# Casting most expert weights to bf16 copies in DRAM ahead of their use

### What is the reference?

```python
proj = x @ w_in[i]                                   # pool | q | k | v | gate_pool | gate_attn
pool_out = pool_mixer(u_pool, w_pool[i], pool_scale[i])
attn_out = stick_breaking_attention(q, k, v)         # 8 heads x 64, causal, log space
merged = gates[:, :, 0] * (pool_out @ w_pu[i]) + gates[:, :, 1] * (attn_out @ w_au[i])
x = layer_norm(DEEPNORM_ALPHA * x + merged @ w_o[i], ln1_g[i], ln1_b[i])
moe_out = hierarchical_moe(x, w_rg[i], b_rg[i], w_re[i], b_re[i], w_eg[i], w_eu[i], w_ed[i])
ple = jax.nn.sigmoid(x @ w_pg[i]) * (p[i] @ w_pp[i])
x = layer_norm(DEEPNORM_ALPHA * x + moe_out + ple, ln2_g[i], ln2_b[i])
```

### What does the change do?

The weights of 22 of the 32 experts (list `EARLY`: of experts 3 to 31, those with e % 4 other than 2), the weights of the merge and of the output projection, `w_pg`, `w_pp` and p are cast from DRAM to bf16 copies in DRAM by transfers on GpSimd's queue: the small ones and three experts' right behind the first loads, then one transfer for every third unit of attention. Later SyncE loads the copies over its hardware queue, with no cast. The other 10 experts and the overflow steps load as before. The host packs the weights, x and p so that each partition reads one long row, and the zero fill takes source pieces of 8 KB in place of 2 KB.

```diff
--- before.py
+++ after.py
+EARLY = [e for e in range(3, NEXP) if e % 4 != 2]
...
-    xT_d = din("xT", [D, S])
-    pT_d = din("pT", [256, S])
-    win_d = din("w_in", [D, 4096])
+    xT_d = din("xT", [4, 128, 4096])
+    pT_d = din("pT", [128, 2 * S])
+    win_d = din("w_in", [8, 128, 4096])
...
+    h_w = [nc.dram_tensor(n, [NEXP * 128, 4096], BF16).ap() for n in ("weg16", "weu16", "wed16")]
+    gin16_d = nc.dram_tensor("gin16", [4, 128, 4096], BF16).ap()
...
-        zt = R(176, 2, BF16)
+        zt = R(176, 8, BF16)
...
+        nLOAD = [sum((x in EARLY) == (e in EARLY) for x in range(e % 3, e + 1, 3)) for e in range(NEXP)]
...
         @block.sync
         def _(sp):
...
+            sp.wait_ge(d_cpu, 32)
+            sp.wait_ge(s_grp, NG)
+            sp.dma_start(out=flat(wpu_bf), in_=wpu16_d).then_inc(d_pu, 16)
+            sp.dma_start(out=flat(wau_bf), in_=wau16_d).then_inc(d_pu, 16)
...
+            def zeros(to, src, n, a, r):
+                sp.dma_start(out=to[:, a:a + r * n].rearrange("p (r n) -> p r n", n=n), in_=src[:, 0:n].unsqueeze(1).to_broadcast([128, r, n])).then_inc(d_z, 16)
...
+            sp.wait_ge(d_cgin, 64)
+            sp.wait_ge(s_o, NU)
+            for slot, j in ((0, 0), (1, 2), (2, 1), (3, 3)):
+                sp.dma_start(out=flat(gw[slot]), in_=gin16_d[j]).then_inc(d_gw[slot // 2], 16)
+            sp.wait_ge(d_cwo, 64)
+            sp.dma_start(out=flat(wo_bf), in_=wo16_d).then_inc(d_wo, 16)
+            sp.dma_start(out=flat(wpg_bf), in_=wpg16_d).then_inc(d_wpg, 16)
+
+            def load_gate(e):
+                sp.dma_start(out=flat(w_b[e % 3][0]), in_=h_w[0][e * 128:(e + 1) * 128, :]).then_inc(d_hgu[e % 3], 16)
...
                 if e + 3 < NEXP:
                     sp.wait_ge(s_tr, 2 * e + 1)
                     load_rows(e + 3)
+                    if e + 3 in EARLY:
+                        j = EARLY.index(e + 3) // 4
+                        sp.wait_ge(d_cexp[j], 16 * 3 * len(EARLY[4 * j:4 * j + 4]))
+                        sp.wait_ge(s_u, 4 * e + 2)
+                        load_gate(e + 3)
+                        load_up(e + 3)
                 sp.wait_ge(s_ya, nY[2 * e + 1])
                 sp.wait_ge(s_yd, nY[2 * e + 1])
                 sp.dma_start(out=ys_dram[e * CB:(e + 1) * CB, :].rearrange("(p q) n -> p q n", q=2), in_=y_b[e % 2]).then_inc(d_yb[e % 2], 16)
+                if e + 3 in EARLY:
+                    sp.wait_ge(s_dn, nDN[2 * e + 1])
+                    load_down(e + 3)
...
         @block.gpsimd
         def _(pool):
             def win_block(j):
-                pool.dma_start(out=wbf[j], in_=win_d[:, j * 512:(j + 1) * 512].rearrange("(k p) n -> p k n", p=128)).then_inc(d_wb[j], 16)
+                pool.dma_start(out=flat(wbf[j]), in_=win_d[j]).then_inc(d_wb[j], 16)
...
             win_block(3)
+
+            pool.dma_start(out=wpu16_d, in_=wpu_d).then_inc(d_cpu, 16)
+            pool.dma_start(out=wau16_d, in_=wau_d).then_inc(d_cpu, 16)
+            for j in range(4):
+                pool.dma_start(out=gin16_d[j], in_=win_d[4 + j]).then_inc(d_cgin, 16)
+            for (to, w_d) in ((wo16_d, wo_d), (wpg16_d, wpg_d), (wpp16_d, wpp_d), (pT16_d, pT_d)):
+                pool.dma_start(out=to, in_=w_d).then_inc(d_cwo, 16)
+            ncast = [0]
+
+            def cast_next():
+                n, m = ncast[0] // 3, ncast[0] % 3
+                if n < len(EARLY):
+                    rows = slice(EARLY[n] * 128, (EARLY[n] + 1) * 128)
+                    pool.dma_start(out=h_w[m][rows, :], in_=(weg_d, weu_d, wed_d)[m][rows, :]).then_inc(d_cexp[n // 4], 16)
+                    ncast[0] += 1
+
+            for n in range(9):
+                cast_next()
...
-            pool.dma_start(out=wpu_bf, in_=wpu_d.rearrange("(k p) n -> p k n", p=128)).then_inc(d_pu, 16)
-            pool.dma_start(out=wau_bf, in_=wau_d.rearrange("(k p) n -> p k n", p=128)).then_inc(d_pu, 16)
             for it in range(NU + 1):
...
                     mask_a(it - 1)
+                    if it % 3 == 0:
+                        cast_next()
...
-            pool.wait_ge(s_o, NU)
-            gate_block(0, 4).then_inc(d_gw[0], 16)
-            gate_block(1, 6).then_inc(d_gw[0], 16)
-            gate_block(2, 5).then_inc(d_gw[1], 16)
-            gate_block(3, 7).then_inc(d_gw[1], 16)
...
                 if base(s):
-                    if n + 3 < NEXP:
+                    if n + 3 < NEXP and n + 3 not in EARLY:
                         load_gate(n + 3)
                         load_up(n + 3)
                         pool.wait_ge(s_dn, nDN[s + 1])
```

More of the change, by code:

```diff
@@ L38 @@
 NTAB = T_P + 1
[L39 to L42, removed]
+ZX = NROW * D // 128
+ZY = NOV * CO * D // 128
+NZ = -(-(ZX // 4096) // 4) + (ZX % 4096 > 0) + 2 + (ZY % 2048 > 0)
 def build():
@@ L51, in build @@
     x_d = din("x", [S, D])
-    xT_d = din("xT", [D, S])
-    pT_d = din("pT", [256, S])
-    win_d = din("w_in", [D, 4096])
-    wpool_d = din("w_pool", [4, 128, 128])
+    xT_d = din("xT", [4, 128, 4096])
+    pT_d = din("pT", [128, 2 * S])
+    win_d = din("w_in", [8, 128, 4096])
+    wpool_d = din("w_pool", [128, 512])
     pscale_d = din("pscale", [128, 4])
-    wpu_d = din("w_pu", [512, D])
-    wau_d = din("w_au", [512, D])
-    wo_d = din("w_o", [D, D])
+    wpu_d = din("w_pu", [128, 4 * D])
+    wau_d = din("w_au", [128, 4 * D])
+    wo_d = din("w_o", [128, 8 * D])
     ln1g_d = din("ln1_g", [D])
@@ L66, in build @@
     wed_d = din("w_ed", [NEXP * 128, 4096])
-    wpg_d = din("w_pg", [D, D])
-    wpp_d = din("w_pp", [256, D])
+    wpg_d = din("w_pg", [128, 8 * D])
+    wpp_d = din("w_pp", [128, 2 * D])
     ln2g_d = din("ln2_g", [D])
@@ L75, in build @@
     ys_dram = nc.dram_tensor("ysorted", [NROW, D], F32).ap()
+    h_w = [nc.dram_tensor(n, [NEXP * 128, 4096], BF16).ap() for n in ("weg16", "weu16", "wed16")]
+    gin16_d = nc.dram_tensor("gin16", [4, 128, 4096], BF16).ap()
+    wpu16_d = nc.dram_tensor("wpu16", [128, 4 * D], BF16).ap()
+    wau16_d = nc.dram_tensor("wau16", [128, 4 * D], BF16).ap()
+    wo16_d = nc.dram_tensor("wo16", [128, 8 * D], BF16).ap()
+    wpg16_d = nc.dram_tensor("wpg16", [128, 8 * D], BF16).ap()
+    wpp16_d = nc.dram_tensor("wpp16", [128, 2 * D], BF16).ap()
+    pT16_d = nc.dram_tensor("pT16", [128, 2 * S], BF16).ap()
     acc_dram = nc.dram_tensor("accum", [S, D], F32).ap()
@@ L263, in build @@
         d_sc = sem("d_sc")
-        d_wg = [sem("d_wg%d" % j) for j in range(3)]
-        d_wu = [sem("d_wu%d" % j) for j in range(3)]
+        d_cpu = sem("d_cpu")
+        d_cgin = sem("d_cgin")
+        d_cwo = sem("d_cwo")
+        d_cexp = [sem("d_cexp%d" % j) for j in range(-(-len(EARLY) // 4))]
+        d_hgu = [sem("d_hgu%d" % j) for j in range(3)]
+        d_hd = [sem("d_hd%d" % j) for j in range(3)]
+        d_wgu = [sem("d_wgu%d" % j) for j in range(3)]
         d_wd = [sem("d_wd%d" % j) for j in range(3)]
@@ L348, in build, with flat @@
         GATES = [(pair, cc, tc) for pair in range(2) for cc in range(4) for tc in range(4)]
+        def flat(w):
+            return w.rearrange("p k n -> p (k n)")
         @block.sync
@@ L357, in _ @@
             sp.dma_start(out=br_bc, in_=br_d.partition_broadcast(128)).then_inc(d_misc, 16)
+            sp.wait_ge(d_cpu, 32)
+            sp.wait_ge(s_grp, NG)
+            sp.dma_start(out=flat(wpu_bf), in_=wpu16_d).then_inc(d_pu, 16)
+            sp.dma_start(out=flat(wau_bf), in_=wau16_d).then_inc(d_pu, 16)
             sp.wait_ge(s_zt, 1)
             zrows = xs_dram.rearrange("r d -> (r d)").rearrange("(p n) -> p n", p=128)
-            for (a, w) in ZCUT:
-                sp.dma_start(out=zrows[:, a:a + w].rearrange("p (r n) -> p r n", n=1024), in_=zt[:, 0:1024].unsqueeze(1).to_broadcast([128, w // 1024, 1024])).then_inc(d_z, 16)
@@ L364, in _ @@
[L364 to L367, removed]
-            sp.dma_start(out=tabs, in_=tab_d).then_inc(d_tab, 16)
+            orows = ys_dram[NEXP * CB:NROW, :].rearrange("r d -> (r d)").rearrange("(p n) -> p n", p=128)
+            zf = zt.bitcast(F32)
@@ new lines, in zeros @@
+            def zeros(to, src, n, a, r):
+                sp.dma_start(out=to[:, a:a + r * n].rearrange("p (r n) -> p r n", n=n), in_=src[:, 0:n].unsqueeze(1).to_broadcast([128, r, n])).then_inc(d_z, 16)
+            for a in range(0, ZX - ZX % 4096, 16384):
+                r = min(4, (ZX - a) // 4096)
+                zeros(zrows, zt, 4096, a, r)
+            if ZX % 4096:
+                zeros(zrows, zt, ZX % 4096, ZX - ZX % 4096, 1)
+            zeros(orows, zf, 2048, 0, 8)
+            zeros(orows, zf, 2048, 8 * 2048, ZY // 2048 - 8)
@@ new lines, in _ @@
+            if ZY % 2048:
+                zeros(orows, zf, ZY % 2048, ZY - ZY % 2048, 1)
+            sp.dma_start(out=tabs, in_=tab_d).then_inc(d_tab, 16)
+            sp.wait_ge(d_cgin, 64)
[5 more added lines that the diff above has]
+            sp.dma_start(out=flat(wpg_bf), in_=wpg16_d).then_inc(d_wpg, 16)
@@ L371, in _, with load_up, load_down @@
```

(62 more changed lines are left out.)

### Where does the old version spend its time?

The page is one execution under the profiler, slowest core; times in us unless marked ns, Lnnn a source line. Parts: engine busy times, 40 slices in busy tenths (PEclk is TensorE's granted clock), DMA queues, the critical chain, the costliest instruction groups (busy, mean ns, idle before and its releaser), DMA issues.

```text
span 2097.0 us, 30068 instructions; the slowest of 8 cores (2054.1 to 2097.0 us)
## 1 busy us (share of the span) xinstructions
PE 1447.4 (69%) x9587; PEld 823.1 (39%) x9587; DVE 608.1 (29%) x1130; ACT 740.5 (35%) x1131; POOL 619.2 (30%) x818
## 2 busy tenths in 40 slices
PE   4997667777774999757766016457677777676787
PEld 1432222222221444333334015345565555565533
DVE  0632222222221222455554401111122222122247
ACT  0338888888885222212222002111122222122212
POOL 4223332223331222412222372122322333233040
PEclk9998999999998999888887558778888888888889
DMA  9309910000003700531113689999999999999794
GB/s 149 41 1 298 342 49 1 1 0 1 1 1 49 113 1 1 113 90 61 61 61 81 177 191 187 182 195 182 183 191 178 191 182 184 187 179 190 213 322 176
DMA packets 92004, 262.47 MB, mean 125 GB/s; under 512 B 25040, under 2 KB 37712, under 8 KB 75728
## 3 DMA queue, kind: packets, MB, share of 16 engines
q0 software_dynamic: 58016, 162.23, 44.0%
q1 hardware_dynamic: 33840, 98.33, 13.6%
HBM read 491.28 MB, written 94.11 MB: 279 GB/s over the span
## 4 chain that ended last, share of the span: by engine, by line
PE 39%; DMA 25%; ACT 14%; DVE 8%; issue 7%; POOL 3%; another core or an unknown queue 2%; DVEq 0%; ACTq 0%; SPq 0%; POOLq 0%
DMA arena<-xsorted,arena 17%; PE ps L510 5%; ACT arena L694 5%; PE ps L633 5%; ACT arena L707 4%; ACT arena L699 4%; PE ps L607 4%; PE ps L617 4%; PE ps L440 4%; DMA arena<-x 3%; PE ps L513 3%; PE ps L554 3%; DMA arena<-w_eu,arena 2%; POOL xsorted L1259 1%
## 5 line engine op out<-in xcount | busy, mean ns | idle before, releaser
L590 PE MATMUL ps<-arena 72*128 72x72 bf16 x760 | 50.9, 227 | 299.0 <-DMA arena<-xsorted,arena 233.4
L468 PE MATMUL ps<-arena 128*128 128x512 bf16 (+3 forms) x320 | 114.1, 359 | 139.3 <-ACT arena L707 84.2
L866 DVE TENSOR_TENSOR arena<-arena 128x1024 bf16<-128x1024 bf16 (+7 forms) x176 | 94.5, 537 | 316.5 <-PE ps L471 310.5
L633 PE MATMUL ps<-arena 128*72 128x512 bf16 x760 | 182.0, 379 | 0.3 <-ACT arena L780 0.2
L765 ACT COPY arena<-ps 128x576 bf16<-128x576 bf16 (+1 forms) x63 | 38.6, 613 | 374.4 <-PE ps L590 374.4
L607 PE MATMUL ps<-arena 128*128 128x144 bf16 (+1 forms) x2016 | 170.6, 248 | 0.0
L590 PEld LDWEIGHTS ps<-arena 72*128 72x128 bf16 x760 | 43.0, 109 | 319.9 <-issue 312.6
L699 ACT ACTIVATE arena<-arena 128x128 bf16<-128x128 f32 (+2 forms) x192 | 155.1, 808 | 34.3 <-DVE arena L866 17.9
L617 PE MATMUL ps<-arena 128*128 128x144 bf16 (+1 forms) x2016 | 160.5, 239 | 7.1 <-DMA arena<-w_eu,arena 7.1
L707 ACT ACTIVATE arena<-ps 128x128 bf16<-128x128 f32 (+2 forms) x192 | 146.4, 762 | 29.0 <-PE ps L471 27.0
L694 ACT ACTIVATE arena<-ps 128x128 f32<-128x128 f32 (+2 forms) x192 | 147.8, 770 | 17.3 <-PE ps L453 16.8
(11 more groups left out here) (182 smaller groups left out, 2381.9 us busy)
## 6 DMA issues: line engine op xcount, KB each, us to landing
arena<-w_eg POOLq DMA_DIRECT2D x32, 1024.0 KB, 19.6
arena<-w_eu POOLq DMA_DIRECT2D x32, 1024.0 KB, 25.2
arena<-w_ed POOLq DMA_DIRECT2D x32, 1024.0 KB, 26.6
ysorted<-arena SPq DMA_DIRECT2D x32, 576.0 KB
xsorted<-arena SPq DMA_DIRECT2D x16, 1024.0 KB, 17.0
ysorted<-arena SPq DMA_DIRECT2D x7, 2048.0 KB, 23.3
arena<-xsorted SPq DMA_DIRECT2D x32, 288.0 KB
arena<-w_in POOLq DMA_DIRECT2D x8, 1024.0 KB, 30.1
```

The source lines that it names most:

```text
L468: pe.matmul(PBp[:, a:b], lhsT=triU, rhs=sp_u[:, a:b], start=True, stop=False)
L633: ins = pe.matmul(bank(6 + hh)[0:b - a, :], lhsT=hT[s % 2][:, dc, a:b], rhs=wd[:, dc, hh * 512:(hh + 1) * 512], start=(dc == 0), stop=(dc ...
L866: dve.tensor_tensor(out=Sb[:, c0:], in0=Sb[:, c0:], in1=SPb[u % 2][:, c0:], op=ALU.add).then_inc(s_s, 1)
```

### How fast was the old version?

| | |
|---|---|
| time, median of 3 | 2098.61 us (2096.79 to 2161.56) |
| the profiled execution: its time, its span on the slowest core | 2098.79 us, 2097.0 us |
| TensorE matmuls busy | 1447.4 us (69%) |
| ScalarE, GpSimd, VectorE busy | 740.5, 619.2, 608.1 us |
| software queue, hardware queue: moved | 162.23 MB, 98.33 MB |
| software queue, hardware queue: packets' share of 16 engines | 44.0%, 13.6% |
| first step of the experts, last step (about) | 1253 us, 1965 us |

### What did the forecast say?

Transfers were taken to bound the expert stage. Gains of 130 (experts), 35 (earlier waits), 15 (merge's wait) and 5 (start), less 10 (late masks), made 175 us: 1924 us forecast, 1870 to 1985 us 8 times in 10.

### Faster or slower?

Run time went up by 5.4%.

The changed kernel takes 2212.99 us (2207.2 to 2259.71, 4 runs) against 2098.36 us before: the ratio is 1.054, 95% interval 1.0513 to 1.0566. Disturbed runs are left out of every ratio.

A forecast was written before the change was run, and what follows sets the result against it.

The forecast's parts named there:

- The expert stage: Expert stage: transfers bound it; with copies 16 to 16.5 us per expert, 130 us back, plus 35 of earlier waits.
- The merge's wait for its weights: Ahead of the merge: TensorE's wait of 22.7 us for weights was to give back 15 us.
- The casts: In attention, on the software queue: 66 MB and about 11 MB more were to take some 450 us of DMA time.
- The quiet DMA engines in attention: Attention: a DMA busy share of 0.17 was taken as room for the casts' some 450 us.
- The strongest other side: Attention: full software queue stalls GpSimd, masks and pooling edges come late, attention loses more than experts gain; 2150 us; slower 0.04.
- the 10 us counted for late masks: Attention: a loss of 10 us from GpSimd's late masks, subtracted in the forecast sum.

### Why was the prediction wrong?

The forecast was 1924 us and a clear gain; measured were 2212.99 us, 5.4% slower than before.

The main cause is a queue order that the prediction did not look at. The change moved the merge's weight loads from GpSimd's queue to SyncE's, where they stand behind the zero fill of the sorted tables; and the zero fill, which ran alone at 329 GB/s before, now shared the DMA engines with the casts, one packet each in turn (667 to 667 in a stretch of 150 us), and got 36 GB/s. Its issues held SyncE until 896 us and its last bytes landed at about 930 us (before the change, at about 270 us); attention ended at 655 us, and TensorE stood still for 282 us. That is 260 us more than before, against 143.5 us gained in the expert stage. Three runs isolate it. With the zero fill issued on GpSimd's queue, in pieces of 1 MB, and nothing else moved, TensorE's wait fell from 282 to 70 us. With the casts cut in half rows, same bytes, same order, it fell to 23 us. With no expert cast early and the same order it was 9.8 us.

Point by point:

- The expert stage, forecast as bound by transfers, 16 to 16.5 us per expert after the change and 165 us gained: right in kind. It came to 16.7 us per expert and 143.5 us. The closeness of the 16.7 is in part luck: TensorE was to need 15.6 us of it and took 14.0, at a granted clock of 0.92 in place of 0.86; the transfers were to need 15 and took 14.3; and the rest, in which neither bound the stage, was larger than forecast.
- The merge's wait for its weights, 22.7 us, was to give back 15 when the copies come over the hardware queue: this step failed. It priced the loads at the hardware queue's speed and did not ask what was ahead of them in that queue. It cost 260 us. When the casts are done in time, the step holds: with twelve experts cast early the wait was 10.4 us, 12 us less than before.
- The casts were to take some 450 us of DMA time: mis-sized. The rate came from casting loads that land on chip, 43.46 MB in 267 us, 163 GB/s, 6.4 us for 1 MB, which makes some 495 us and not 450. And from DRAM to DRAM the casts moved 14.55 MB in 138 us, 105 GB/s, 9.9 us for 1 MB. The 77.5 casts of 1 MB take some 770 us, and with about 100 us of zero fill they cannot end before attention does. That is a second cost of its own: with the zero fill on GpSimd's queue and with the casts in half rows alike, the casts ran on past the merge, and the first output projection waited 60 us for x. With twelve experts cast early this wait was gone.
- The quiet DMA engines in attention (busy share 0.17) were taken as room without a count against a deadline. The room is the 655 us until attention ends; the need was some 870 us.
- The strongest other side was to be GpSimd standing still at its casts, so that attention suffers. That did not happen: attention's last matmul came at 654.5 us, 659.3 before, so neither this loss nor the 10 us counted for late masks was seen. The kernel did get slower, but by another way.

Why a cast from DRAM to DRAM costs 1.5 times a casting load was not tried. A cast reads two bytes of f32 from DRAM for each byte of bf16 that it writes, and writes that into DRAM as well, so 105 GB/s landed are, by this estimate, some 315 GB/s of DRAM traffic per core; a casting load of 163 GB/s reads some 326. The two agree, which fits a limit on DRAM traffic per core. Smaller pieces leave it much the same: with half rows the casts landed 113 GB/s, some 340 of traffic. Over whole stretches in which both queues work, the traffic is the same again: 5.33 MB of zeros and three times 14.55 MB of casts in 150 us are 327 GB/s, and with half rows 13.58 MB and three times 6.27 MB in 100 us are 324. The Trainium skill, "HBM Reference", section "Specifications (TRN2)", gives about 358 GB/s for each of the two cores that share a stack; no run here separates a limit on DRAM traffic from one of the DMA engines.

### What carries over to other kernels?

Work that is moved into an idle stretch needs two sums before it is called free: its own duration, from rows with the same source and destination, against the time at which the stretch ends; and what every other queue still has to deliver in that stretch. DMA engines that take turns by packet divide bandwidth by packet size, so a queue with 8 KB packets starves beside contiguous DRAM copies; cutting the background transfer into smaller rows gave part of it back (36 to 136 GB/s, of 329 alone). A load with a deadline does not belong in a queue behind bulk work that has none, unless that work is sure to be through in time.

### What did the hardware show that was not expected?

- Turns are counted in packets, whatever they hold: 36-element rows of 144 bytes took as many turns as cast packets (590 to 593 in 20 us), and a load of 144 KB went from 5.3 to 56.0 us.
- SyncE is held by its own issues when its queue is slow: the issue of one zero-fill transfer of 7 MB kept it for 232 us in the changed kernel (with no expert cast early, no transfer of the zero fill kept it for more than 23 us), and what came later in its program was issued that much later.
- Pieces of 4 KB in place of whole rows did not slow the casts: 20.53 MB in 181 us (113 GB/s) from 400 to 600 us, against 105 GB/s for whole rows.
- TensorE's granted clock was 0.50 in the 279 us without work, and 0.92 in the expert stage, where it had been 0.86 while TensorE waited more.
